# A first weight transfer moved to another queue, two norms reordered on VectorE, and one half product put ahead of the router

### What does this kernel compute?

```python
def modulate(h, shift, scale):
    return h * (1.0 + scale[:, None, :]) + shift[:, None, :]
...
        u = modulate(rmsnorm(h, g_norm_mix[l]), sh1, sc1)      # the first of the two norms
        z = u @ w_in[l]
...
        h = h + gt1[:, None, :] * (merged @ w_out[l])
        v = modulate(rmsnorm(h, g_norm_ffn[l]), sh2, sc2)      # the second
        h = h + gt2[:, None, :] * hierarchical_moe(v, ...)
...
def hierarchical_moe(h, w_rg, b_rg, w_re, b_re, w_gate, w_up, w_down):
    g_logits = (t @ w_rg).astype(jnp.float32) + b_rg           # the router's products
    ...
    for e in range(N_EXPERTS):
        hid = jax.nn.silu(t @ w_gate[e]) * (t @ w_up[e])
        out = out + combine[:, e:e + 1] * (hid @ w_down[e])
```

### What does the change do?

The first weight unit is issued from ACT's queue, behind X, the constants, the small tensors and `c`. The last row chunk is copied out of PSUM by ACT. At both norms DVE adds both tiles before it multiplies tile 0 by the gain rows, and at both the last tile's gain product comes behind tile 0's diagonal. PE makes the first of the first expert's four halves ahead of the router's products; the transposes of the router's result follow the second half.

```diff
@@ ada_act
+            elif j == 2 * FF_CHUNKS - 1:
+                a.wait_ge("ada_spread", j + 1)
+                a.act(ada_rows[:, j - FF_CHUNKS, :], PS[:, 7, :], sem="rows_added")
@@ ada_rows_dve
-            if j >= FF_CHUNKS:
+            if FF_CHUNKS <= j < 2 * FF_CHUNKS - 1:
@@ ff_dve, the end of the second layer
                 for n in range(2):
                     added(0, n)
-                v.wait_ge("gain_rows", 1)
-                gained(0)
                 v.wait_ge("used", v.half + 1)
                 for n in range(2):
                     added(1, n)
                 tile_mean_dve(v, 2 * DEPTH, 0)
+                v.wait_ge("gain_rows", 1)
+                gained(0)
+                tile_mean_dve(v, 2 * DEPTH, 1)
+                diagonal_dve(v, 2 * DEPTH, 0)
                 gained(1)
-                diagonal_dve(v, 2 * DEPTH, 0)
-                tile_mean_dve(v, 2 * DEPTH, 1)
                 diagonal_dve(v, 2 * DEPTH, 1)
@@ experts_pe
-            narrow_pe(p, 3, 5)
             up = up_halves_pe(p, 0)
             next(up)
+            narrow_pe(p, 3, 5)
+            next(up)
             narrow_turn_pe(p, 3)
-            next(up)
             next(up)
@@ block2_dve, the second norm
             added(0, 1)
-            gained(0, 1)
             v.wait_ge("used", v.half + 1)
             added(1, 1)
             tile_mean_dve(v, 5, 0)
-            gained(1, 1)
+            gained(0, 1)
             diagonal_dve(v, 5, 0)
             tile_mean_dve(v, 5, 1)
+            gained(1, 1)
             diagonal_dve(v, 5, 1)
@@ block.sync
-            for u in range(DENSE_UNITS):
-                if u == 1:
-                    sp.wait_ge("ld_x", 16)
+            sp.wait_ge("ld_x", 16)
+            for u in range(1, DENSE_UNITS):
@@ block.scalar, behind the load of c
+            e.dma_start(staged(0), wall[0:1, :, :].rearrange("o p n -> p (o n)")).then_inc(sems[landed(0)], 16)
```

### What did one profiled run look like?

The page is one execution under the profiler, slowest core; times in us unless marked ns, Lnnn a source line. Parts: engine busy times, 40 slices in busy tenths (PEclk is TensorE's granted clock), DMA queues, the critical chain, the costliest instruction groups (busy, mean ns, idle before and its releaser), DMA issues.

```text
span 1545.0 us, 19591 instructions
## 1 busy us (share of the span) xinstructions
PE 1468.8 (95%) x7256; PEld 1135.4 (73%) x7256; DVE 993.1 (64%) x1401; ACT 740.7 (48%) x1017; POOL 141.7 (9%) x137
## 2 busy tenths in 40 slices
PE   6999999999999999999999999989998799999995
PEld 5787787888888788787787878767777688655552
DVE  5787767776777788767677878766557565121114
ACT  4645576454444554467645444434664344233222
POOL 0453000000000047100000000000000000000000
PEclk9999999999999999999999999999999799999998
DMA  7444333467667453444356776743324073799994
GB/s 298 168 151 163 135 128 120 168 234 295 252 264 280 169 191 136 143 137 150 118 181 253 263 264 245 280 159 137 113 105 164 11 276 132 278 421 421 392 403 186
DMA packets 45296, 323.77 MB, mean 210 GB/s; under 512 B 5265, under 2 KB 5393, under 8 KB 6673
## 3 DMA queue, kind: packets, MB, share of 16 engines
q1 hardware_dynamic: 38304, 278.94, 48.7%
q0 software_dynamic: 4608, 33.56, 5.7%
q10 hardware_dynamic: 2290, 10.02, 1.7%
HBM read 321.45 MB, written 1.05 MB: 209 GB/s over the span
## 4 chain that ended last, share of the span: by engine, by line
PE 79%; DVE 9%; ACT 5%; issue 4%; DMA 2%; ACTq 0%; POOL 0%; SPq 0%; DVEq 0%
PE PS L248 75%; PE PS L253 4%; DMA stage<-wexp 2%; DVE w_lo L269 1%; DVE PR L280 1%; ACT S L262 1%; ACT L262 1%; ACT w_hi L262 1%; DVE S L269 1%; DVE a_lo L280 1%; DVE X L269 1%; DVE S L280 1%; DMA cact<-c 1%; ACT PR L262 1%; ACT a_hi L262 1%
## 5 line engine op out<-in xcount | busy, mean ns | idle before, releaser
L269 DVE TENSOR_TENSOR w_lo<-stage,w_hi 128x1024 fp32r<-128x1024 f32 x370 | 462.0, 1260 | 241.0 <-ACT w_hi L262 240.7
L262 ACT ACTIVATE w_hi<-stage 128x1024 fp32r<-128x1024 f32 x370 | 388.6, 1056 | 472.1 <-PE PS L248 471.6
L248 PE MATMUL PS<-w_hi,a_hi 128*128 128x512 f32 x1040 | 420.3, 404 | 14.0 <-DVE w_lo L269 6.5
L248 PE MATMUL PS<-w_hi,a_lo 128*128 128x512 f32 x1040 | 407.7, 392 | 0.0
L248 PE MATMUL PS<-w_lo,a_hi 128*128 128x512 f32 x1040 | 407.6, 392 | 0.0
L248 PEld LDWEIGHTS PS<-w_hi,a_hi 128*128 128x128 f32 x1040 | 196.5, 189 | 63.6 <-issue 10.4
L248 PEld LDWEIGHTS PS<-w_hi,a_lo 128*128 128x128 f32 x1040 | 196.2, 189 | 42.9
L248 PEld LDWEIGHTS PS<-w_lo,a_hi 128*128 128x128 f32 x1040 | 196.8, 189 | 38.7 <-issue 1.0
L310 POOL TENSOR_TENSOR st<-st,mhalf 128x8 f32<-128x8 f32 (+3 forms) x28 | 30.7, 1096 | 957.9 <-DVE st L276 957.5
L248 PE MATMUL PS<-w_hi,h_hi 128*128 128x512 f32 (+1 forms) x232 | 93.4, 403 | 1.6 <-issue 1.0
L262 ACT ACTIVATE PR<-PS 128x512 f32<-128x512 f32 (+4 forms) x63 | 31.0, 492 | 125.2 <-PE PS L248 118.7
(11 more groups left out here) (249 smaller groups left out, 1836.3 us busy)
## 6 DMA issues: line engine op xcount, KB each, us to landing
stage<-wall SPq DMA_DIRECT2D x170, 1024.0 KB, 4.9
stage<-wexp SPq DMA_DIRECT2D x96, 1024.0 KB, 9.4
PR<-wada POOLq DMA_DIRECT2D x32, 1024.0 KB, 8.5
G<-gate_b ACTq DMA_DIRECT2D x2, 1536.0 KB, 8.5
lsm<-small ACTq DMA_DIRECT2D x3, 563.0 KB, 3.7
X<-x_in ACTq DMA_DIRECT2D x1, 1024.0 KB, 7.5
PR<-rows ACTq DMA_DIRECT2D x1, 1024.0 KB, 4.3
out<-S ACTq DMA_DIRECT2D x2, 512.0 KB, 2.7
```

Of the source, the lines that this page charges most:

```text
L248: ins = self.e.matmul(out, lhsT, rhs, start=start, stop=stop, skip_group_check=True)
L262: self.tell(self.e.activation(out, in_, func, **kw), sem, chain)
L269: self.tell(self.e.tensor_tensor(out, a, b, op), sem, chain)
```

### What were the times without the change?

| | |
|---|---|
| time, median of 3 runs (lowest to highest) | 1550.92 us (1548.5 to 1552.14) |
| the profiled execution's own time | 1546.75 us |
| its span | 1545.0 us |
| PE busy | 1468.8 us (95%) |
| PE's share of the chain that ended last | 79% |
| copy of the last row chunk on DVE | 0.68 us, begun at 1008.12 |
| two gain products of tile 0 at the first norm, DVE | 1.41 us, begun at 1010.42 |
| one gain product of half a tile at the second norm, DVE | 0.69 us, begun at 1194.05 |
| router's products on PE | begun at 1207.85, first expert's begun at 1212.80 |
| router's chain on DVE | from 1215.99 |
| landing of the constants / of `c` | 8.4 / 9.0 us after the issue |

### What was predicted before the run?

The prediction took the kernel to be bound by PE, 95% busy, yet idle behind data at the places changed. Terms of 1.2, 1.7, 0.8 and 1.6 us sum to 5.3 us, giving 1545.6 us, range 1541 to 1550.

### What happened to the run time?

Run time stayed within half a per cent, down by 0.41%.

Over five runs the changed kernel takes 1543.11 us (1539.5 to 1545.55), the kernel before 1549.67 us (1548.29 to 1552.14). The ratio is 0.9959 with a 95% interval of 0.9944 to 0.9974: faster by 6.4 us, between 4.0 and 8.7 (the ratio applied to 1549.67). The profiled execution took 1543.55 us, its span is 1540.9 us, 4.1 us under that of before.

The account below looks back on a forecast made before the run.

Parts of the forecast that it names:

- Start: PE's first transposes and first split: constants land about 2 us sooner, the first unit near 12 us; counted 1.2 us.
- First norm: PE's 6.16 us idle until tile 0's diagonal: row copy and gain products leave the path; counted 1.7 of 2.1 us.
- Second norm: PE's 4.44 us idle before the diagonal: one gain product (0.69 us) leaves the path; counted 0.8 us.
- Router: PE's 4.11 us wait for `a_lo`: filled by twelve products, router's products run near full clock, ending 2 us sooner; counted 1.6.
- The experts' transfers should move along: Experts' weight transfers, gated by the router and by freed places, should move along with the 5.3 us gain.
- The way to end slower: First unit about 3 us late, first half at low clock ahead of router's products, outweighing norms: 1554.5 us; slower, chance 0.06.

### Why was the prediction right?

The forecast was 1545.6 us, a gain of 5.3 us as a sum of four shorter waits of PE; the measured ratio is 0.9959 (0.9944 to 0.9974), a gain of 6.4 us (4.0 to 8.7), and 1543.11 us. The direction and the four places held, though not each term; the first norm was counted as the largest, and in two of three comparisons the router was. The main cause of the 6.4 us is that PE waits less for data at the start and at the two norms (by traces 0.92, 1.53 and 0.73 us), and that the router's 24 products, no longer behind a long idle, run at full clock: 2.79 us instead of 4.95. Of the 2.5 us between the time forecast and the time measured, 1.25 are the starting point: the forecast took off from a median of 1550.92 us, and five runs gave 1549.67.

- **Start, counted 1.2 us, measured 0.92.** The first weight unit goes behind the small loads; the constants came 2.48 us sooner, close to the 2 us forecast, and the unit landed at 12.66 us, where the forecast said near 12. The term is too large because this late landing held up the first split, which moved by 0.88 us only.
- **First norm, counted 1.7 us, measured 1.53.** The copy and tile 0's gain products left the path, and as forecast ACT's squares behind a weight split then ended last: DVE idled 0.56 us for them. The same 1.53 us was seen with the norms changed alone.
- **Second norm, counted 0.8 us, measured 0.73,** also with the norms alone. The count is above its own source, one product of 0.69 us.
- **Router, counted 1.6 us, measured 1.0, 1.8 and 2.5 in three comparisons.** The mechanism held: the first expert's half doesn't pay by filling the hole but by keeping the clock up for the router's products, whose result a chain of small DVE operations waits for. Twelve added products in the hole, with no work moved, shortened the way from the first router product to the first down product from 38.04 to 35.38 us; the half itself, alone, only to 37.04, and within the whole change to 36.23. In all four traces with the hole filled the router's products took 2.79 to 2.83 us, in all four without 4.35 to 5.10. What the term left out is that PE, done earlier with its halves, then idles 3.46 us instead of 0.76 before the expert counts, and these ran at half clock: 2.52 us (2.80 with the half alone) instead of 1.65. It also left out that four transposes further on came at the higher clock (0.66 us instead of 1.11), which gave half of that back; that the term came out near 1.8 us in the first pair is in part luck. In the cleanest pair, the change with and without the half, the way fell from 38.63 to 36.15 us, 2.48 in all. By ratios the half is worth 0.05% alone and 0.25% beside the other parts, the first with 0.13% either way and the second, a difference of two ratios, with nearly 0.2% (an estimate from their intervals), so its size in the mean isn't settled.
- **The experts' transfers should move along: they did.** From the first down product to the end it is 299.05 us against 299.11. (In the second trace of the changed kernel it is 303.47, where low-clock stretches cost more.)
- **The way to end slower didn't come about.** It needed a unit about 3 us late and the half at low clock, ahead of the router's products; the unit let the split start 0.88 us earlier, and the half ran at 1.00 in all three traces of kernels that make it there. The 1554.5 us named for it doesn't follow from its terms: 3 us for the unit and about 2 us for 5 us of products in the 3 us of hole left to them, less 2.5 us for the norms, give some 1553.4 us.

The steps between one trace of the kernel before and one of the changed kernel, without a loss of 1.6 us by a lower clock in the attention, sum to 5.7 us (4.1 + 1.6); the measured ratio says 6.4. The difference of 0.7 us is well inside the interval of 4.0 to 8.7. That the 1.6 us are scatter and not the change's is borne out by the kernel with the half alone, which lost as much at the same place with unchanged code ahead of it. The start, the norms and the half, each alone, gained 0.04, 0.12 and 0.05%, 0.21% in sum; the whole gained 0.41% and, on another chip, 0.42%. Why it is twice the sum in the middle of the intervals stays open: either scatter or an effect of where each execution's low clock falls. No run tells these apart.

By the Trainium skill, "TensorE: Matmul & The Clock Gate", Part 1, the throttled state is the default one, activity releases it, and how many products run slowly differs from run to run. The traces agree: 0.54 for the router's products behind 4.11 us of idle and 1.00 behind 0.37 us, and the same 32 diagonal products took 5.19 to 6.71 us at the first norm in two kernels that are alike there.

### What carries over to other kernels?

Ahead of a short product on which a long chain waits, look at what PE did just before: work that keeps it busy until then can nearly halve the product's time (here 4.95 to 2.80 us), even work that is thrown away. Where work is moved into a hole, look for the hole that it leaves elsewhere. A change worth a few tenths of a per cent is read step by step between two traces and from repeated times, never from two spans.

### What did the runs show of the hardware that was not expected?

- Low-clock stretches come in different places from one execution of a kernel to the next, also without a long idle of PE before. Between 128 and 136 us the granted clock was 1.00 in the kernel before and 0.79 in the second trace of the changed kernel, with PE busy for 6.07 of the 8 us in both. Between 1136.3 and 1139 it was 0.52 in the first trace of the changed kernel, behind 1.98 us of idle, and cost 1.6 us; behind the same 1.98 us the kernel before kept full clock.
- Behind a long idle the first products need not be slow: with the norms changed alone the router's products began at full clock behind 4.19 us of idle (0.28 us each), and lost it among themselves.
- This scatter is of the size of the change: twelve runs with the half alone went from 1543.53 to 1552.93 us.
- More work gave a shorter way: 2.8 us of products added in a hole of PE made the stretch behind it 2.66 us shorter.
